# Latent attention in a two-block transformer: one gate's products move from an own stage into the attention steps

## Chip, cores, metric

The kernel runs on one core of a Trainium2 chip. The metric is the device time of one execution in microseconds. The time before is the median of 3 runs, 2642.93 us (2642.85 to 2646.84).

## The reference, cut to what matters

The program computes two blocks, one behind the other, on 512 tokens of 1024 channels. The change touches only the second, which has two hybrid layers (DEPTH 2). Each adds a gated linear recurrence and a latent attention of 8 heads:

```python
proj = h @ w_in
x_lru, q_down, kv_down, k_rope, gate_a, gate_b = jnp.split(proj, IN_SPLIT_POINTS, axis=-1)
y_a = rg_lru(causal_depthwise_conv(x_lru, conv_w, conv_b), ...)
y_b = mla(q_down, kv_down, k_rope, ...)
y = jax.nn.sigmoid(gate_a) * y_a + jax.nn.sigmoid(gate_b) * y_b
x = x + g_m * (y @ w_out)
# in rg_lru
r = jax.nn.sigmoid(xb @ w_a + b_a)
i = jax.nn.sigmoid(xb @ w_x + b_x)
log_a = -LRU_C * r * jax.nn.softplus(-a_param)
a = jnp.where(reset, 0.0, jnp.exp(log_a))
mult = jnp.where(reset, 1.0, jnp.sqrt(-jnp.expm1(2.0 * log_a)))
b_in = xf * i * mult            # h[t] = a[t] * h[t-1] + b_in[t]
```

Attention is causal; it is computed in blocks of 128 queries, with keys of 128 + 64 (rotary) dimensions.

## The kernel before, in words

Activations lie transposed: channels on the 128 partitions, 512 tokens along a row, so that 1024 channels are KD = 8 tiles. A dense product takes its weights through a ring of three places (RING = 3). A slot is 1 MB of weights, giving two output tiles of 128 channels; `slot` issues 48 matmuls for it (8 k-tiles, 2 output tiles, and `three` products of the high and low halves x_hi, x_lo, w_hi, w_lo). For each slot SP loads w_raw (`load_slot`), ACT copies it to w_hi (`split_hi`, L1026), and DVE writes w_lo in the raw weights' place (`split_lo`, L1503). Both are done two slots ahead (`split_ahead`). `slot_done` counts slots finished by TensorE, and gives the place free for the next load. Each engine works strictly in its own written order; semaphores join them.

A hybrid layer is a list of stages (`_STAGES`): xlru (4 slots), gate_b (4), qkv (2), gate_a (4), out2 (4), and the feed-forward stages.

The gate stage is the ten slots of gate_b, qkv and gate_a. In front of each of its first eight slots TensorE does two full-precision products for one tile t of the recurrence (L855, L856, banks 4 to 7). ACT takes the sigmoids (L1260, L1261) and `tanh(decay4 * r)` (L1263); DVE (`lru_a`) makes 2T / (1 + T) with a reciprocal (L1990), the decay, and its square's complement; ACT takes the root (L1267, `lru_root`); DVE (`lru_b`) multiplies the input by root and gate and runs the scan (L2010). The last product of the latents' squares (L860, L861) stands ahead of slot 8. Its roots (`latent_roots`), and DVE's norms and rope of the latents, are done beside slots 8 and 9; `latents_ready` lets the attention begin. All twenty output tiles of the stage are evicted by ACT (L1296).

The attention then works pair by pair of heads. `proj2` makes nine projections for a pair (L875, L878 and L881, banks 0 and 1 in turn), evicted by ACT (`proj_take`, L1308); `rope2` turns the rotary part on DVE. Then come 32 steps i, eight for each pair, q = i % 4 being the query block. In step i TensorE issues the scores of step i + 2 (L893, L894, the mask L895), up to two projections of the next pair (`ahead`), at q = 0 the product with the values of the head that is finished (`values2`, L904, bank 7), and the transposes of the weights (L926), for which it waits for DVE's scaling (`weights2`, L2052 and L2055). DVE takes the maxima (`max2`, L2046), and ACT exponentials (`exps2`, L1316) and copies of the transposes (L1331). `head2` on DVE gates a finished head (L2060), adds the recurrence (L2062), and splits the sum into x_hi and x_lo (L1463, L1465), over the layer's input, which is no longer needed. Before the steps, DVE multiplies the recurrence by gate_a (L2068), 8 tiles. Then the out2 product follows (`products`), whose first slots have been loaded and split before.

POOL only issues loads of modulation weights (`load_columns`) and, in the first block, adds and subtracts spectra (L526, L528).

## Time and profile before

| | |
|---|---|
| median of 3 runs | 2642.93 us |
| the profiled execution | 2643.06 us |
| its span in the profile | 2641.2 us |
| TensorE, matmuls | 2517.8 us busy, 95% |
| VectorE (DVE) | 1698.4 us, 64% |
| ScalarE (ACT) | 966.5 us, 37% |
| GpSimd (POOL) | 103.3 us, 4% |
| mean granted TensorE clock | 0.973 of full speed |

Both hybrid layers have the same form. In the first, the gate stage runs from about 1255 to 1380 us and the attention steps to 1505; in the second from 1965 to 2090 and to 2216. A granted clock of 1.00 is 2.4 GHz, 0.50 is 1.2 GHz; a mean between them is a mixture over the stretch.

### The profile page before, as it was taken

The numbers are of one execution on the slowest core, as the hardware profiler recorded it, in microseconds if no ns is written. First come the engines' busy times: TensorE is split into PE (matmuls) and PEld (weight loads), VectorE is DVE, ScalarE is ACT, GpSimd is POOL, SyncE is SP. The second block draws the span as 40 slices with busy tenths as digits, with TensorE's granted clock in tenths as the row PEclk, the third lists the DMA queues.
The fourth block names the chain that finished last, engine by engine and source line by source line (L and its number), as shares of the span: only waits on it lengthen the run. The fifth ranks groups of instructions, "written<-read, shape, count | busy, mean of one in ns | idle before, by whom it ended". The sixth has DMA issues, their size and how long they took to land.

```text
span 2641.2 us, 27017 instructions
## 1 busy us (share of the span) xinstructions
PE 2517.8 (95%) x10690; PEld 1923.6 (73%) x10690; DVE 1698.4 (64%) x2154; ACT 966.5 (37%) x1274; POOL 103.3 (4%) x186
## 2 busy tenths in 40 slices
PE   7998869999998999999999999999999999999997
PEld 4884338788887788887774578888877646788886
DVE  7886587865656855668985585555699755733334
ACT  4324334422424422333654342222346543422221
POOL 0111000000000000000000000000000000000000
PEclk9998779999999999999999899999999999999998
DMA  7461002455552454553221025554522210223222
GB/s 281 153 232 40 16 16 104 133 178 188 181 171 88 138 180 168 176 167 112 89 81 46 25 96 167 170 182 153 178 103 83 68 36 33 84 97 98 96 91 77
DMA packets 66423, 315.36 MB, mean 119 GB/s; under 512 B 7127, under 2 KB 12631, under 8 KB 45304
## 3 DMA queue, kind: packets, MB, share of 16 engines
q1 hardware_dynamic: 41240, 222.39, 24.4%
q0 software_dynamic: 25056, 91.24, 10.6%
q8 instruction: 85, 1.39, 0.2%
q14 instruction: 42, 0.34, 0.0%
HBM read 311.50 MB, written 2.10 MB: 119 GB/s over the span
## 4 chain that ended last, share of the span: by engine, by line
PE 84%; DVE 11%; ACT 1%; issue 1%; DMA 1%; SPq 0%; DVEq 0%; ACTq 0%
PE psum L556 24%; PE psum L557 23%; PE psum L558 23%; PE psum L875 2%; DVE rstd L1354 1%; DVE squares L1402 1%; PE psum L894 1%; DVE x_lo L1397 1%; PE psum L689 1%; PE psum L904 1%; PE psum L748 1%; PE psum L893 1%; DVE w_lo L1503 1%; DMA big<-in_ada_first 1%; PE psum L926 1%
## 5 line engine op out<-in xcount | busy, mean ns | idle before, releaser
L556 PE MATMUL psum<-x_hi,w_hi 128*128 128x512 f32 x1968 | 782.8, 398 | 15.8 <-DVE squares L1452 10.7
L557 PE MATMUL psum<-x_lo,w_hi 128*128 128x512 f32 x1968 | 768.0, 390 | 0.0
L558 PE MATMUL psum<-x_hi,w_lo 128*128 128x512 f32 x1968 | 767.9, 390 | 0.0
L1503 DVE TENSOR_TENSOR w_lo<-w_raw,w_hi 128x2048 fp32r<-128x2048 f32 (+1 forms) x192 | 418.8, 2181 | 340.4 <-ACT w_hi L1026 338.0
L1026 ACT ACTIVATE w_hi<-w_raw 128x2048 fp32r<-128x2048 f32 (+1 forms) x192 | 350.5, 1826 | 527.2 <-DMA w_raw<-in_w 526.9
L556 PEld LDWEIGHTS psum<-x_hi,w_hi 128*128 128x128 f32 x1968 | 370.9, 188 | 109.8 <-issue 22.5
L557 PEld LDWEIGHTS psum<-x_lo,w_hi 128*128 128x128 f32 x1968 | 370.9, 188 | 78.7 <-issue 5.3
L558 PEld LDWEIGHTS psum<-x_hi,w_lo 128*128 128x128 f32 x1968 | 370.5, 188 | 78.4
L556 PE MATMUL psum<-hidden_hi,w_hi 128*128 128x512 f32 x912 | 356.4, 391 | 0.0
L558 PE MATMUL psum<-hidden_hi,w_lo 128*128 128x512 f32 x912 | 354.9, 389 | 0.0
L557 PE MATMUL psum<-hidden_lo,w_hi 128*128 128x512 f32 x912 | 354.8, 389 | 0.0
L1540 DVE CUSTOM_DVE_ANT_0 ada_w<-ada_w,cond_row,vec 128x1024 f32<-128x1024 f32 x164 | 210.7, 1285 | 14.0 <-DMA ada_w<-in_ada 7.1
L557 PEld LDWEIGHTS psum<-hidden_lo,w_hi 128*128 128x128 f32 x912 | 171.2, 188 | 36.1 <-issue 0.7
L556 PEld LDWEIGHTS psum<-hidden_hi,w_hi 128*128 128x128 f32 x912 | 171.2, 188 | 36.0 <-DVE hidden_lo L1423 0.5
L558 PEld LDWEIGHTS psum<-hidden_hi,w_lo 128*128 128x128 f32 x912 | 171.2, 188 | 35.8
L519 POOL DMA_DIRECT2D ada_w<-in_ada x164 | 86.8, 530 | 1686.9 <-DVE mods L1540 1135.8
L1586 DVE TENSOR_TENSOR t<-psum,staging 128x512 f32<-128x512 f32 x42 | 29.0, 691 | 101.4 <-ACT staging L1090 101.4
L1594 DVE SCALAR_TENSOR_TENSOR residual<-psum,mods,residual 128x512 f32<-128x512 f32 x64 | 47.9, 749 | 57.9 <-PE psum L558 57.9
L1090 ACT ACTIVATE staging<-psum 128x512 f32<-128x512 f32 x42 | 25.1, 597 | 164.0 <-PE psum L558 164.0
L2046 DVE TENSOR_REDUCE cols<-psum 128x1 f32<-128x128 f32 (+1 forms) x64 | 31.4, 491 | 78.8 <-PE psum L895 77.9
L1576 DVE TENSOR_TENSOR t<-staging 128x512 f32<-128x512 f32 x64 | 44.3, 692 | 54.3 <-ACT staging L1081 51.8
L989 ACT ACTIVATE squares<-residual 128x512 f32<-128x512 f32 x49 | 30.8, 628 | 122.1 <-DVE residual L1594 82.3
(387 smaller groups left out, 2565.5 us busy)
## 6 DMA issues: line engine op xcount, KB each, us to landing
w_raw<-in_w SPq DMA_DIRECT2D x160, 1024.0 KB, 4.9
ada_w<-in_ada POOLq DMA_DIRECT2D x164, 512.0 KB, 4.0
w_raw<-in_w SPq DMA_DIRECT2D x32, 704.0 KB, 4.1
big<-in_ada_first SPq DMA_DIRECT2D x12, 768.0 KB, 14.2
big<-in_ada POOLq DMA_DIRECT2D x10, 512.0 KB, 5.7
extra<-in_w_uq SPq DMA_DIRECT2D x8, 384.0 KB, 3.1
residual<-in_xT SPq DMA_DIRECT2D x2, 1024.0 KB, 9.6
cond_row<-in_c_row SPq DMA_DIRECT2D x4, 512.0 KB, 5.7
```

Source lines behind the costliest of these rows:

```text
L519: eng.dma_start(place_of_n, a["ada%d" % layer][m - LATE_AT if layer == 0 else m]).then_inc(loaded.sem, 16)
L556: mm(o, w_h, x_h, start=first, stop=False)
L557: mm(o, w_h, x_l, start=False, stop=False)
L558: return mm(o, w_l, x_h, start=False, stop=last)
L875: ins = mm(B(count % 2), w_q[:, k, o * P:(o + 1) * P], big[:, 24 + k, :], start=k == 0, stop=k == 1)
L989: act(sq[:, m % 2, :] if m else t1[:], h[:, m, :], ACT.Square).then_inc(part_squared.sem, 1)
L1026: act(wh[:, r, 0:st.floats], raw[:, r, 0:st.floats], ACT.Copy).then_inc(w_hi_ready.sem, 1)
L1503: v.tensor_tensor(wl[:, r, 0:n], raw[:, r, 0:n], wh[:, r, 0:n].bitcast(f32), ALU.subtract).then_inc(w_split.sem, 1)
L1540: me.count(v.tensor_tensor_reduce(at_n, at_n, cond_row[:], 1.0, V("ada_b%d" % layer, m), ALU.mult, ALU.add, mods[:, layer % 2, m:m + 1]).t ...
L1576: used(v.tensor_tensor(t1[:], staging[:, q % 2, :], staging[:, q % 2, :], ALU.mult), q, wait=True)
L1594: me.count(v.scalar_tensor_tensor(h[:, s, :], B(2 * r), mods[:, buf, col + s:col + s + 1], h[:, s, :], ALU.mult, ALU.add).then_inc(taken.s ...
L2046: me.count(v.reduce_max(negmax[:, c:c + 1], B(2 + c, (q + 1) * P), AX, negate=True).then_inc(S("negmax2").sem, 1), S("negmax2"))
```

## The change

- The order of the stages becomes xlru, qkv, gate_b; gate_a is no stage of its own any more. Its 192 matmuls are cut into 24 parts of 8 (`gate_part`), one in each of the attention steps 0 to 23, three parts to an output tile, in bank 1. ACT takes tanh of each finished tile (`gate_take`), and DVE multiplies it into the recurrence (`gated`).
- All sigmoids of the layer become tanh of half the argument; the missing (1 + tanh) is added where the gate is multiplied, and the factors of one half sit in scales.
- The recurrence goes by two tiles in each of the first four slots, over four buffers for each of its intermediate results. The decay is an Exp on ACT; 1 - decay = (decay + 1) * tanh(half the exponent) replaces the reciprocal. The product of root and input is done by POOL. The order on ACT is four gate activations, two Exp, two Tanh, then the two roots of the pair before.
- The projections of pairs 1 to 3 use bank 0 alone (pair 0: banks 0 and 7), spread over steps 2 to 7 of a pair, partly after the gate part.
- As gate_a needs x_hi and x_lo up to step 23, `head2` only gates and adds; `head_split` splits heads 0 to 6 in steps 25 to 31, one in each, and head 7 at the end. The weights of gate slots 2 and 3 and of out2 slots 0 and 1 are split in steps 2, 8, 14 and 20, and SP's loads of them stand between those of the projections' weights.

```diff
-    _STAGES += [("xlru", 4, 8, 2), ("gate_b", 4, 8, 2), ("qkv", 2, 8, 2), ("gate_a", 4, 8, 2),
+    _STAGES += [("xlru", 4, 8, 2), ("qkv", 2, 8, 2), ("gate_b", 4, 8, 2), ("gate_a", 4, 8, 2),
...
+        self.outs = {"k": 4, "v": 6, "gateup": 1, "down": 0, "out2": 0, "gate_a": 0}.get(name, mt)
...
+        tanh_of = [big[:, 16 + n, :] for n in range(4)]
+        gate_in = [big[:, 20 + n, :] for n in range(4)]
+        decay_of = [big[:, 28 + n, :] for n in range(4)]
+        gate_of = (big[:, 16, :], big[:, 17, :])
+        gate_parts = 3 * KD
...
+            return 7 if pair == 0 and o % 2 else 0
...
-        ahead = {2: (0, 1), 3: (2, 3), 4: (4, 5), 5: (6, 7), 6: (8,)}
+        ahead = {2: (0, 1), 3: (2, None), 4: (3, 4), 5: (5, None), 6: (6, 7), 7: (8, None)}
...
-                for st in hybrid[l][:4]:
-                    load_stage(st, 3 if st is hybrid[l][0] else 0)
-                load_slot(hybrid[l][4], 0)
-                load_slot(hybrid[l][4], 1)
-                for pair in range(HEADS2 // 2):
+                load_stage(hybrid[l][0], 3)
+                load_stage(hybrid[l][1])
+                load_stage(hybrid[l][2])
...
+                load_slot(gate, 0)
+                load_slot(gate, 1)
+                load_pair(0)
+                load_slot(gate, 2)
+                load_pair(1)
+                load_slot(gate, 3)
+                load_pair(2)
+                load_slot(out2, 0)
+                load_pair(3)
+                load_slot(out2, 1)
+                load_stage(out2, 2)
...
+                for t in range(KD):
+                    eng.wait_ge(S("m_ready").sem, KD * l + t + 1)
+                    b = extra[:, t % 4, :]
+                    me.count(g.tensor_tensor(b, b, big[:, t, :], ALU.mult).then_inc(S("input_scaled").sem, 1), S("input_scaled"))
+
+            load_columns(stages[5:13])
+            lru_inputs(0)
+            load_columns(stages[13:])
+            lru_inputs(1)
...
+                gates = [(st, s) for st in hybrid[l][1:3] for s in range(st.slots)]
...
+                    if n < KD // 2:
+                        for t in (2 * n, 2 * n + 1):
...
+                                eng.wait_ge(S("gates_read").sem, KD * l + t - 1)
+                            mm(B(bank), LRU_W[:, t, :], big[:, t, :], start=True, stop=True)
+                            mm(B(bank + 1), LRU_W[:, 8 + t, :], big[:, t, :], start=True, stop=True).then_inc(S("gates_out").sem, 1)
+                    if n == KD // 2:
+                        eng.wait_ge(S("gates_read").sem, KD * (l + 1))
...
-                    if count >= 2:
-                        eng.wait_ge(S("proj_evacuated").sem, count - 1)
+                    bank = proj_bank(pair, o)
+                    if count:
+                        eng.wait_ge(S("proj_evacuated").sem, count if pair else max(0, count - 1))
...
+                        if o == 0:
+                            eng.wait_ge(w_split.sem, g + 1)
+                        eng.wait_ge(S("gate_read").sem, KD * l + m)
+                    for i in range(KD * part, KD * part + KD):
+                        k, which = i // 3, i % 3
+                        w = slice((2 * k + o) * P, (2 * k + o + 1) * P)
+                        ins = mm(B(1), (wl if which == 2 else wh)[:, g % RING, w], (xl if which == 1 else xh)[:, k, :],
+                                 start=i == 0, stop=i == 3 * KD - 1)
+                    if part == 2:
+                        ins.then_inc(slot_done.sem if o else S("gate_half").sem, 1)
...
+                    now, late = ahead.get(i % 8, (None, None)) if pair + 1 < HEADS2 // 2 else (None, None)
                     if i + 2 < steps2:
                         scores2(i + 2)
-                    if pair + 1 < HEADS2 // 2:
-                        for o in ahead.get(i % 8, ()):
-                            proj2(pair + 1, o)
+                    if now is not None:
+                        proj2(pair + 1, now)
                     if i and q == 0:
                         values2(i // 4 - 1)
+                    if i < gate_parts:
+                        gate_part(i)
+                    if late is not None:
+                        proj2(pair + 1, late)
...
+                eng.wait_ge(S("gate_read").sem, KD * (l + 1))
...
-                    me.count(act(tanh_of[t % 2], B(bank), ACT.Sigmoid, bias=V("ba%d" % l, t)).then_inc(me.done.sem, 1), me.done)
-                    act(big[:, 29 + t % 2, :], B(bank + 1), ACT.Sigmoid, bias=V("bx%d" % l, t)).then_inc(S("gates_read").sem, 1)
-                    eng.wait_ge(*me.own())
-                    act(tanh_of[t % 2], tanh_of[t % 2], ACT.Tanh, scale=decay4[:, n:n + 1]).then_inc(S("tanh_ready").sem, 1)
+                    if t >= 4:
+                        eng.wait_ge(S("scanned").sem, n - 3)
+                    act(tanh_of[t % 4], B(bank), ACT.Tanh, bias=half_bias[:, 8 * l + t:8 * l + t + 1], scale=0.5).then_inc(S("gate_tanh").sem, 1)
+                    act(gate_in[t % 4], B(bank + 1), ACT.Tanh, bias=half_bias[:, 16 + 8 * l + t:17 + 8 * l + t], scale=0.5).then_inc(S("gates_read").sem, 1)
+
+                def lru_decay(t):
+                    n = KD * l + t
+                    eng.wait_ge(S("gate_tanh").sem, n + 1)
+                    act(decay_of[t % 4], tanh_of[t % 4], ACT.Exp, bias=decay_exp[:, n:n + 1], scale=decay_exp[:, n:n + 1]).then_inc(S("decay_ready").sem, 1)
+                    eng.wait_ge(S("decay_ready").sem, n + 1)
+                    act(tanh_of[t % 4], tanh_of[t % 4], ACT.Tanh, bias=decay2[:, n:n + 1], scale=decay2[:, n:n + 1]).then_inc(S("tanh_ready").sem, 1)
 
...
+                    eng.wait_ge(evacuated.sem, hybrid[l][2].evac0)
+                    eng.wait_ge(staging_used.sem, hybrid[l][0].staged0 + KD)
...
+                        lru_gates(2 * n + 1)
+                        lru_decay(2 * n)
+                        lru_decay(2 * n + 1)
+                    if n == KD // 2:
+                        latent_roots()
+                    if 1 <= n <= KD // 2:
+                        lru_root(2 * n - 2)
+                        lru_root(2 * n - 1)
+                    if n == KD // 2 - 1:
+                        latent_squares()
...
-                    if o == 0 and pair == 1:
-                        eng.wait_ge(S("gates_used").sem, KD * (l + 1))
...
+                    if m % 2:
+                        eng.wait_ge(slot_done.sem, g + 1)
+                    else:
+                        eng.wait_ge(S("gate_half").sem, KD // 2 * l + m // 2 + 1)
+                    if m >= 2:
+                        eng.wait_ge(S("gated").sem, KD * l + m - 1)
+                    act(gate_of[m % 2], B(1), ACT.Tanh, scale=0.5).then_inc(S("gate_read").sem, 1)
...
+                    if i < gate_parts and i % 3 == 2:
+                    if i < gate_parts and i % 6 == 2:
+                        split_hi(hybrid[l][3].slot0 + 2 + i // 6)
...
+            me.count(v.tensor_scalar(decay2[:, :], decay4[:, :], 0.5, None, ALU.mult).then_inc(me.done.sem, 1), me.done)
+            me.count(v.tensor_scalar(decay_exp[:, :], decay4[:, :], -1.0, None, ALU.mult).then_inc(me.done.sem, 1), me.done)
+            me.count(v.tensor_scalar(half_bias[:, :], V("ba0", 0, 32), 0.5, None, ALU.mult).then_inc(me.done.sem, 1), me.done)
...
-                    me.count(v.tensor_scalar(t1[:], r, 1.0, None, ALU.add).then_inc(me.done.sem, 1), me.done)
-                    me.count(v.reciprocal(t1[:], t1[:]).then_inc(me.done.sem, 1), me.done)
-                    eng.wait_ge(*me.own())
-                    me.count(v.scalar_tensor_tensor(extra[:, 3, :], r, 2.0, t1[:], ALU.mult, ALU.mult).then_inc(S("tanh_used").sem, 1), S("tanh_used"))
-                    me.count(v.tensor_tensor(extra[:, 3, :], extra[:, 3, :], small[:, 7, :], ALU.max).then_inc(me.done.sem, 1), me.done)
-                    me.count(v.tensor_scalar(decay_of(t), extra[:, 3, :], -1.0, 1.0, ALU.mult, ALU.add).then_inc(me.done.sem, 1), me.done)
-                    me.count(v.scalar_tensor_tensor(extra[:, 1 + t % 2, :], extra[:, 3, :], -2.0, extra[:, 3, :],
-                                                                ALU.add, ALU.mult).then_inc(S("m2_ready").sem, 1), S("m2_ready"))
+                    me.count(v.scalar_tensor_tensor(t1[:], decay_of[t % 4], 1.0, tanh_of[t % 4], ALU.add, ALU.mult).then_inc(me.done.sem, 1), me.done)
+                    eng.wait_ge(*me.own())
+                    me.count(v.tensor_tensor(t1[:], t1[:], small[:, 7, :], ALU.max).then_inc(me.done.sem, 1), me.done)
+                    me.count(v.tensor_scalar(decay_of[t % 4], t1[:], -1.0, 1.0, ALU.mult, ALU.add).then_inc(me.done.sem, 1), me.done)
+                    me.count(v.scalar_tensor_tensor(extra[:, t % 4, :], t1[:], -2.0, t1[:], ALU.add, ALU.mult).then_inc(S("m2_ready").sem, 1), S("m2_ready"))
...
-                    eng.wait_ge(S("m_ready").sem, KD * l + t + 1)
-                    b = extra[:, 1 + t % 2, :]
-                    me.count(v.tensor_tensor(b, b, big[:, t, :], ALU.mult).then_inc(me.done.sem, 1), me.done)
-                    eng.wait_ge(*me.own())
-                    me.count(v.tensor_tensor(b, b, big[:, 29 + t % 2, :], ALU.mult).then_inc(S("in_gate_used").sem, 1), S("in_gate_used"))
-                    eng.wait_ge(*me.own())
-                    me.count(v.tensor_tensor_scan(big[:, t, :], decay_of(t), b, 0.0, ALU.mult, ALU.add).then_inc(me.done.sem, 1), me.done)
+                    eng.wait_ge(S("input_scaled").sem, KD * l + t + 1)
+                    b = extra[:, t % 4, :]
+                    me.count(v.scalar_tensor_tensor(b, gate_in[t % 4], 1.0, b, ALU.add, ALU.mult).then_inc(me.done.sem, 1), me.done)
+                    me.count(v.tensor_tensor_scan(big[:, t, :], decay_of[t % 4], b, 0.0, ALU.mult, ALU.add).then_inc(S("scanned").sem, 1), S("scanned"))
...
+                    if n < KD // 2:
+                        lru_a(2 * n)
+                        lru_a(2 * n + 1)
+                    if 1 <= n <= KD // 2:
+                        lru_b(2 * n - 2)
+                        lru_b(2 * n - 1)
+                    if n <= KD // 2:
                         split_ahead(*gate)
...
-                split_ahead(*gates[KD])
-                split_ahead(*gates[KD + 1])
+                split_ahead(*gates[KD // 2 + 1])
...
-                    me.count(v.tensor_tensor(t1[:], B(7), big[:, 8 + hd, :], ALU.mult).then_inc(S("head2").sem, 1), S("head2"))
-                    eng.wait_ge(*me.own())
-                    me.count(v.tensor_tensor(t1[:], t1[:], big[:, hd, :], ALU.add).then_inc(me.done.sem, 1), me.done)
-                    eng.wait_ge(*me.own())
-                    split(xh[:, hd, :], xl[:, hd, :], t1[:])
+                    me.count(v.scalar_tensor_tensor(t1[:], big[:, 8 + hd, :], 1.0, B(7), ALU.add, ALU.mult).then_inc(S("head2").sem, 1), S("head2"))
+                    eng.wait_ge(*me.own())
+                    me.count(v.tensor_tensor(big[:, hd, :], t1[:], big[:, hd, :], ALU.add).then_inc(me.done.sem, 1), me.done)
+                    eng.wait_ge(*me.own())
+
+                def gated(m):
+                    eng.wait_ge(S("gate_read").sem, KD * l + m + 1)
+                    me.count(v.scalar_tensor_tensor(big[:, m, :], gate_of[m % 2], 1.0, big[:, m, :], ALU.add, ALU.mult).then_inc(S("gated").sem, 1), S("gated"))
+                    eng.wait_ge(*me.own())
+
+                def head_split(hd):
+                    eng.wait_ge(slot_done.sem, hybrid[l][4].slot0)
+                    split(xh[:, hd, :], xl[:, hd, :], big[:, hd, :])
-                for t in range(KD):
-                    me.count(v.tensor_tensor(big[:, t, :], big[:, t, :], big[:, 16 + t, :], ALU.mult).then_inc(S("gates_used").sem, 1), S("gates_used"))
-                    eng.wait_ge(*me.own())
+                    if 3 <= i <= gate_parts and i % 3 == 0:
+                        gated(i // 3 - 1)
+                    if i < gate_parts and i % 6 == 2:
+                        split_lo(hybrid[l][3].slot0 + 2 + i // 6)
+                    if i > gate_parts:
+                        head_split(i - gate_parts - 1)
+                head_split(HEADS2 - 1)
```

## Rows read from the trace of the kernel before

**Rows 1.** The page's chain that ended last, by engine

```profile
PE 84%; DVE 11%; ACT 1%; issue 1%; DMA 1%; SPq 0%; DVEq 0%; ACTq 0%
```

**Rows 2.** Busy time by stage; stretch, length, engines' busy us (instructions), granted clock

```profile
1965.00:2091.00 126.00, 125.26 (x518) 96.92 (x516) 115.17 (x106) 74.36 (x86) 0.00 (x0) 1.00 0.27 89
2102.00:2190.00 88.00, 84.83 (x305) 42.82 (x306) 47.31 (x112) 37.46 (x104) 0.00 (x0) 0.98 0.11 35
1390.00:1478.00 88.00, 84.78 (x312) 43.29 (x311) 47.66 (x113) 38.85 (x107) 0.00 (x0) 1.00 0.11 35
2190.00:2211.00 21.00, 16.78 (x61) 8.58 (x59) 11.95 (x28) 6.49 (x20) 0.00 (x0) 0.91 0.00 1
1478.00:1501.00 23.00, 18.94 (x62) 9.81 (x60) 11.97 (x28) 6.83 (x21) 0.00 (x0) 0.77 0.00 0
```

**Rows 3.** Chain, second layer's gate stage: start us, us, what

```profile
1977.37 0.86 PE psum L855 x2
...
1978.23 0.86 PE psum L856 x2
...
1990.02 0.86 PE psum L855 x2
...
2090.26 1.33 issue
```

**Rows 4.** TensorE's timeline in the steps: start, us, line, idle before

```profile
2124.99 0.44 PE L926 MATMUL psum<-ident,big 128*128 128x128 f32 x2 [0.28 <-DVE big L2055]
...
2134.53 0.23 PE L895 MATMUL psum<-causal_b,ident_b 128*128 128x128 bf16 x1
...
2135.93 0.44 PE L926 MATMUL psum<-ident,squares 128*128 128x128 f32 x2 [1.17 <-DVE squares L2055]
```

**Rows 5.** Chain after head 5: start us, us, what

```profile
2193.44 0.44 DVE x_hi L1463
...
2193.90 0.70 DVE x_lo L1465
...
2194.82 0.36 DVE big L2055
...
2195.21 0.70 DVE cols L2046
```

**Rows 6.** Busy time where the granted clock fell, columns as in rows 2

```profile
2166.00:2170.00 4.00, 4.00 (x6) 1.57 (x6) 0.99 (x4) 0.85 (x3) 0.00 (x0) 0.57 0.00 0
2196.00:2202.00 6.00, 5.86 (x21) 3.14 (x21) 2.34 (x8) 2.65 (x9) 0.00 (x0) 0.72 0.01 3
1483.00:1491.00 8.00, 7.75 (x23) 4.33 (x23) 3.29 (x10) 2.95 (x9) 0.00 (x0) 0.57 0.00 0
```

**Rows 7.** Groups in the second layer's gate stage: count, busy us, mean ns, idle

```profile
L1990 DVE RECIPROCAL t<-t 128x512 f32<-128x512 f32 x8 | 26.8, 3352 | 0.3
...
L1503 DVE TENSOR_TENSOR w_lo<-w_raw,w_hi 128x2048 fp32r<-128x2048 f32 x11 | 25.2, 2292 | 0.5
...
L1026 ACT ACTIVATE w_hi<-w_raw 128x2048 fp32r<-128x2048 f32 x10 | 19.1, 1906 | 4.4 <-DMA w_raw<-in_w 4.4
...
L1296 ACT ACTIVATE big<-psum 128x512 f32<-128x512 f32 x20 | 10.9, 594 | 42.6 <-PE psum L558 42.6
...
L2010 DVE TENSOR_TENSOR_SCAN big<-big,extra 128x512 f32<-128x512 f32 x4 | 4.9, 1225 | 0.1
```

**Rows 8.** TensorE's timeline, the last head's product

```profile
2211.33 4.63 PE L904 MATMUL psum<-extra,big 128*128 128x512 f32 x8 [0.69 <-ACT extra L1331]
```

**Rows 9.** POOL's additions in the first block: ns min/median/max

```profile
L526 POOL TENSOR_TENSOR ring_f<-ring_f,big x4: 1265/1470/1680, 234.9 to 268.5; 128x512 f32<-128x512 f32 x4
```

**Rows 10.** ACT's timeline: tanh after sigmoid, and before the first exponential

```profile
1968.93 0.68 ACT L1261 ACTIVATE big<-psum,vec 128x512 f32<-128x512 f32 x1
...
1969.50 0.72 ACT L1263 ACTIVATE big<-big,lru_decay 128x512 f32<-128x512 f32 x1
...
2101.79 1.28 ACT L1316 ACT_TABLE_LOAD   x1
```

93 lines of the change are left out of this document (38 added, 55 removed).

## The prediction

> **What bounds the kernel now.** I began with the page's chain by engine: TensorE carries 84% of it and VectorE 11% [rows 1]. So a gain must come from stretches in which TensorE stands still or runs at a reduced clock. The table by stage (second hybrid layer, then the first) shows where those are [rows 2]. In the gate stage TensorE is busy 125.26 of 126 us at granted clock 1.00: nothing is to be had there. In the attention loop, over the six heads in which gate work will be added, it is busy 84.83 of 88 us (84.78 of 88 in the first layer), and in the last pair of heads 16.78 of 21 us (18.94 of 23, at clock 0.77). DVE is busy in 115.17 of the 126 us of the gate stage but in only about half of the loop.
>
> **What moves.** The eight output tiles of gate_a are 4 slots of 48 matmuls. Two successive LRU products start 12.65 us apart, with two pairs of 0.86 us in between [rows 3]; so a slot is 12.65 - 1.72 = 10.93 us, or 0.228 us a matmul, and passing from the full f32 products to the split ones and back costs nothing that shows. The gate stage loses 4 x 10.93 = 43.7 us, and the loop gains 24 parts of 8 x 0.228 = 1.82 us = 43.7 us. TensorE's own work is unchanged. The whole question is which waits the 24 parts fill, and which waits the rest of the change makes.
>
> **Waits filled in steps 0 to 23.** After a finished head DVE gates it, adds it, and splits it, then scales the next step's exponentials, and TensorE waits with its transposes: 1.17 us after heads 1, 3 and 5, 0.28 us after heads 0, 2 and 4, where a projection fills some of it [rows 4]. In steps 0 to 23 these are two long and three short ones per layer (the wait for head 5 falls in step 25), 3.2 us, the 88 - 84.8 of the table. The wait is counted from the modelled end of the mask product (2134.53 + 0.23), while in a dense run the next product starts 0.06 us after that one's start, so each wait costs 0.17 more: 2 x 1.34 + 3 x 0.45 = 4.0 us per layer. The gate part stands between the head's product and the transposes, and 1.82 exceeds 1.34; moreover DVE's work there falls by the split (0.44 + 0.70) [rows 5]. I take all 4.0 as gone, 8.0 us for both layers. In the second layer the clock fell to its lower level after such waits: 0.57 over the 4 us from 2166 is 4 x 0.43 = 1.7 us of lost full-speed time [rows 6]; with no waits ahead of it this goes too (the first layer had none in these steps). Gain: 9.7 us.
>
> What these steps take on in exchange: DVE has 4 weight splits of 2.29, 8 gatings of about 0.7 and no head split; ACT has 4 weight copies of 1.91 and 8 tanh of 0.72 [rows 7, 10]. DVE and ACT are each busy about half of the loop, the scores run two steps ahead of the transposes, and the worst step (step 20: rope, head and weight split together, about 8 us of DVE) has a TensorE step of over 7 us beside it and another behind. I charge nothing; without the two steps of lead it would be up to 1 us at each of four splits in each layer. The projections after pair 0 use bank 0 alone, so each waits for the eviction of the one before. The second one of a step has the gate part between (1.82 against an eviction of 0.59 [rows 7]), the first one has the transposes and the next scores: nothing. SP's queue: the loads of gate slots 2 and 3 and of two output slots now stand between the loads of the pairs' weights; each waits for a slot that is done before (steps 5, 11) or together with the projections that the pair load waits for (steps 7, 15). Nothing.
>
> **The last pair, steps 24 to 31.** No gate part is left there, and x_hi and x_lo can only be overwritten once gate_a is done, so seven of the eight splits of a head come here, one a step: 0.44 + 0.70 + semaphores = 1.19 us in front of the next step's scaling, where before there was one per four steps. I follow DVE from the end of head 5's product at 2191.9 us, with its durations [rows 5]: the head's two operations 1.5, the scaling 0.6 (from the end of x_lo to that of the scaling), the maximum up to 0.7, the split 1.19. The transposes of steps 25 to 31 then wait 0.1, 1.4, 0.6, 0 (28), 1.3, 2.3 and 1.6 us, and the last head's product starts at 2212.05, against 2211.33 now [rows 8]. So from product to product this takes 22.4 us, where the second layer took 21.67 (with 1.7 us lost to the clock) and the first 23.3 (with 3.4 lost) [rows 6]: +0.7 and -0.9 at full clock. But the new loop waits some 8 us of 22, more than now (5 to 6), and each such stretch was followed by the lower clock in both layers, so I add about 1.5 us per layer; it is less than the 1.7 to 3.4 seen because half of it falls into DVE's waits. Sum for the last pairs: +0.7 - 0.9 + 3.0 = +2.8 us, between -0.2 (no fall) and +7 (the 3.4 in both).
>
> **The gate stage.** Six slots, eight tiles of the recurrence in the first four. TensorE needs 2 x 1.72 + 10.93 = 14.4 us a slot. DVE has per tile four operations of at most 0.70 before the root [rows 5], and another 0.7 and the scan's 1.23 behind it, 4.7 us, where the reciprocal that goes took 3.35 alone [rows 7]; thus 9.4 + 2.3 (weights) = 11.7 of 14.4. ACT has ten activations of at most 0.72 (7.2), two table loads of 1.28 (2.6) [rows 10], the weight copy (1.9) and two evictions (1.2): 12.9 of 14.4 at most. Each has a slot of lead, because weights are split two slots ahead and banks alternate. Both fit. The tight place is the end: the latents' norms, which the projections wait for, now follow the last two tiles. Counted from the first LRU product (0): slot 3 ends at 57.4, the sums of squares at 60.0; ACT's two roots of the latents, a further two for tiles 6 and 7, to 62.8; POOL's products; DVE's two tiles to about 69, a weight split to 71.2, two reciprocals, three scalings and a rope, 12.1, to 83.3. TensorE ends slot 5 at 81.9, and starts 1.33 us later because of the evictions, as now [rows 3], at 83.2. So the two arrive together. I charge 0.5 us per layer, between 0 and 2.
>
> The product that moves to POOL (eight 128x512 products per layer) has its row in the mirrored spectra: 1265 to 1680 ns for the same form [rows 9], against 0.70 on DVE [rows 5]. It lies beside DVE's work for the tiles after, except for tiles 6 and 7, where the 1.3 is in the sum above.
> The Trainium skill (SBUF - State Buffer, "Who interferes with whom") says that a VectorE instruction with two SBUF inputs and a GpSimd instruction that reads SBUF exclude one another, the later one blocking fully; the spread of 1265 to 1680 ns in rows 9 would agree. By that rule each of the 8 products would hold up DVE by up to one POOL duration: 8 x 1.27 = 10 us per layer, of which DVE's idle 2.7 us per slot would take most, and the entry would be about 1.3 later.
>
> Three small products on the setup columns on DVE (under 0.2 us each) lie where DVE later waits for the first modulation: nothing.
>
> **The sum.** -8.0 - 1.7 + 2.8 + 1.0 = -5.9 us. The profiled execution took 2643.06 us (span 2641.2 and 1.9 around it), 0.13 from the median of 2642.93. 2643.1 - 5.9 = 2637.2 us. A difference of 0.2% (5.3 us) is about the least that can be told from none; the forecast lies at this edge.
>
> **The rivals.**
> First, the clock stays up or falls where DVE sets the pace. Then the last pairs cost nothing and the full 9.7 counts: 2643.1 - 9.7 - 0.2 + 0.5 = 2634. For it: nothing says that a wait of 1.4 must be followed by the lower clock; three of the four waits of 1.17 in steps 0 to 23 were not. Against: both layers show it in the last pair. 0.17.
> Second, the gain is handed back in the last pair: a head split in each step makes DVE the bound, and the lower clock comes in both windows there and reaches the scores and the product of head 6: +7 instead of +2.8, and 1 more at the entry: 2642. 0.20.
> Third, slower: the recurrence no longer fits into six slots. The point from which it decides is small: with ACT at 12.9 and the chain root, POOL, DVE, scan, ACT (the tile four further on may not overwrite before the scan) within two slots, 1.5 us more in each slot make ACT the bound; then every further us counts four times, and the latents come late by it. With POOL's product and DVE excluding one another, 1.3 us per tile in that chain, the entry would be 3 to 6 us late per layer: 2637 + 6 to 12 = 2643 to 2649. Against it: DVE has 2.7 us of air per slot. 0.10.
> Fourth, table switches. Now a tanh follows a sigmoid without a load, but the exponentials are preceded by a load of 1.28 [rows 10]; no row shows exp and tanh behind one another. If they needed different tables, each of the 8 evictions of a gate tile would add 2 x 1.28 us on ACT and hold the next projection's bank by about 1 us: 16 us for both layers, 2653. The Trainium skill (ScalarE: Activation LUTs, "Table sets: the hidden batching unit") lists tanh in the set of exp, and by that no load would come; no row here shows it. 0.05.
>
> **Chances.** Forecast 0.48 (own range 2634 to 2641, about half of it on either side of the edge), rivals 0.17, 0.20, 0.10, 0.05. Faster by over 0.2% (under 2637.6): 0.26 + 0.17 + 0.02 = 0.45. Within 0.2% (2637.6 to 2648.2): 0.22 + 0.18 + 0.06 = 0.46, slower 0.09. The range of 2631 to 2645 leaves out the fourth rival, half of the third, and the ends.
>
> **What would show it.** Right: gate stage shorter by 43.7 us per layer at clock 1.00, no wait of the transposes for DVE's scaling in steps 0 to 23, clock 1.00 there; waits of 1 to 2 us in steps 26 to 31. Wrong: ACT_TABLE_LOAD within the loop; ACT waiting for the scan; TensorE's first projection waiting for the rope of the latents; a projection waiting for an eviction; a gate part that takes more than 1.82 us.

## The result, and the profile after

The changed kernel is slower: 2653.43 us (median of 6 runs, 2647.14 to 2654.02) against 2642.89 us (6 runs, 2635.24 to 2646.84), a ratio of 1.0035 with a 95% interval of 1.0023 to 1.0047. Its profiled execution took 2653.55 us with a span of 2651.7 us, 10.5 us more than that of before. The forecast was 2637.2 us, with a range up to 2645.

The page's chain by engine, which answers to [rows 1], already says where to look: TensorE carries less of it, VectorE and ScalarE more.

```profile
PE 82%; DVE 12%; ACT 3%; issue 1%; DMA 1%; SPq 0%; POOL 0%; DVEq 0%; ACTq 0%
```

The stages again, in the columns of [rows 2]: second layer's gate stage, its loop, its last pair, the four us behind the last head's product; then the first layer's loop and last pair.

```profile
1972.00:2054.00 82.00, 81.25 (x326) 60.75 (x324) 73.86 (x76) 58.90 (x74) 11.77 (x8) 1.00 0.25 85
2055.00:2195.00 140.00, 135.86 (x520) 81.94 (x519) 60.02 (x118) 51.18 (x122) 0.00 (x0) 1.00 0.13 44
2196.00:2222.00 26.00, 19.56 (x63) 9.96 (x62) 18.45 (x39) 6.89 (x21) 0.00 (x0) 0.76 0.09 36
2222.00:2226.00 4.00, 3.98 (x6) 2.18 (x7) 0.00 (x0) 3.27 (x3) 0.00 (x0) 0.50 0.02 4
...
1337.00:1477.00 140.00, 135.85 (x520) 81.84 (x518) 59.87 (x118) 51.34 (x122) 0.00 (x0) 1.00 0.13 44
1478.00:1505.00 27.00, 21.04 (x62) 10.67 (x61) 18.45 (x39) 6.30 (x20) 0.00 (x0) 0.78 0.08 33
```

The gate stage is as dense as it was. In the loop TensorE still stands still for 4.1 of 140 us, although the gate parts were to fill its waits. In the last pair VectorE is busy for 18.45 us instead of 11.95, and the granted clock is 0.76 instead of 0.91 [rows 2].

To add this up I cut TensorE's timeline at the starts of the same instructions in every kernel: the first recurrence product, the first projection (here L911), the mask of step 26, the last head's product, and the output stage's first matmul. "Loop" is from the first projection to the mask of step 26, "pair" from there to the last head's product. All in us, first layer / second layer:

```
                      gate stage      loop            pair          product to output
before                127.07/127.03   96.15/97.84     23.53/21.90   3.73/4.29
after                 83.38/83.38     141.24/141.22   27.75/25.99   4.28/4.29
difference            -43.69/-43.65   +45.09/+43.38   +4.22/+4.09   +0.55/0.00
```

With -0.97 ahead of the first recurrence product, +1.65 between the layers and -0.2 behind them, this is the +10.5 of the span. The loop holds 43.7 us of moved matmuls per layer, and 1.7 us that the clock cost before in the second layer is gone. So apart from both, each loop grew by 1.4 us where 4.0 less was forecast.

What TensorE waits for in the second layer's loop (second line: the first projection, as before the change):

```profile
PE psum L982 <- DVE squares L2127: 3.8, 4, 1.4
PE psum L911 <- DVE big L1552: 1.6, 1, 1.6
```

Four waits for VectorE's scaling of the exponentials, one behind each weight split. The chain through the second of them (start us, us, what) shows how it is made:

```profile
2110.72 1.86 PE psum L955 x8
...
2113.11 1.91 ACT w_hi L1083
2115.02 0.03 issue
2115.05 0.02 DVEq L1578
2115.07 0.04 issue
2115.12 2.29 DVE w_lo L1579
...
2117.52 0.36 DVE squares L2127
```

The gate part ends, ScalarE takes the tile and only then copies the weights; VectorE stands idle for 2.87 us waiting for that copy, takes 2.29 us for w_lo, and only then scales the exponentials that TensorE needs. The four pieces are in series because of where the two halves of the split stand in their engines' order, and not because either engine is full.

In the last pair TensorE's timeline (columns as in [rows 4]) had these waits for VectorE before the change:

```profile
2195.23 0.44 PE L926 MATMUL psum<-ident,big 128*128 128x128 f32 x2 [1.17 <-DVE big L2055]
...
2207.62 0.44 PE L926 MATMUL psum<-ident,big 128*128 128x128 f32 x2 [1.17 <-DVE big L2055]
2209.00 0.55 PE L926 MATMUL psum<-ident,squares 128*128 128x128 f32 x3 [0.94 <-DVE squares L2055]
2209.99 0.66 PE L926 MATMUL psum<-ident,big 128*128 128x128 f32 x4 [0.45 <-DVE big L2055]
```

and has these after it:

```profile
2203.35 0.90 PE L982 MATMUL psum<-ident,big 128*128 128x128 f32 x3 [1.48 <-DVE big L2127]
...
2215.74 0.44 PE L982 MATMUL psum<-ident,big 128*128 128x128 f32 x2 [1.16 <-DVE big L2127]
2218.31 0.90 PE L982 MATMUL psum<-ident,squares 128*128 128x128 f32 x3 [2.13 <-DVE squares L2127]
2220.21 1.12 PE L982 MATMUL psum<-ident,big 128*128 128x128 f32 x4 [1.00 <-DVE big L2127]
```

### The profile page after: what moved, and what is told of

Read it like the earlier page. It is cut to its first block, busy times and chain, and to the rows that moved or that the text cites. A ratio compares the mean times of both kernels' runs of the same rounds, so it can differ in the third digit from the quotient of the medians.

```text
span 2651.7 us, 27028 instructions
## 1 busy us (share of the span) xinstructions
PE 2519.4 (95%) x10690; PEld 1922.3 (72%) x10690; DVE 1640.4 (62%) x2109; ACT 955.4 (36%) x1272; POOL 127.2 (5%) x202
## 4 chain that ended last, share of the span: by engine, by line
PE 82%; DVE 12%; ACT 3%; issue 1%; DMA 1%; SPq 0%; POOL 0%; DVEq 0%; ACTq 0%
PE psum L589 22%; PE psum L590 21%; PE psum L591 21%; PE psum L955 3%; DVE w_lo L1579 2%; PE psum L940 2%; PE psum L930 1%; PE psum L911 1%; DVE rstd L1430 1%; DVE squares L1478 1%; DVE x_lo L1473 1%; PE psum L929 1%; PE psum L722 1%; PE psum L781 1%; ACT w_hi L1083 1%
## 5 line engine op out<-in xcount | busy, mean ns | idle before, releaser
L589 PE MATMUL psum<-x_hi,w_hi 128*128 128x512 f32 x1840 | 729.9, 397 | 16.1 <-DVE squares L1528 10.8
L591 PE MATMUL psum<-x_hi,w_lo 128*128 128x512 f32 x1840 | 718.3, 390 | 0.0
L590 PE MATMUL psum<-x_lo,w_hi 128*128 128x512 f32 x1840 | 718.3, 390 | 0.0
L589 PEld LDWEIGHTS psum<-x_hi,w_hi 128*128 128x128 f32 x1840 | 347.1, 189 | 104.4 <-issue 20.7
L591 PEld LDWEIGHTS psum<-x_hi,w_lo 128*128 128x128 f32 x1840 | 346.4, 188 | 73.2
L590 PEld LDWEIGHTS psum<-x_lo,w_hi 128*128 128x128 f32 x1840 | 347.1, 189 | 71.8 <-issue 3.4
```

Source lines behind the costliest of these rows:

```text
L589: mm(o, w_h, x_h, start=first, stop=False)
L590: mm(o, w_h, x_l, start=False, stop=False)
L591: return mm(o, w_l, x_h, start=False, stop=last)
```

## The experiments

Each kernel is the changed one with the edit shown, unless its text says otherwise, and its ratio is to the kernel before the change, measured beside it. In the expectations "mask of step 24" and "mask of step 26" are one place: the mask of step 26 is issued in step 24. Loop and pair are cut as above. The stretch ahead of the first recurrence product is the same code in all of them and took 1245.5 to 1254.7 us in the profiled executions, without a cause that I looked for; so stretches are compared first, and whole times with their intervals. "From the recurrence on" is the span from its first product to the end: 1387.0 us before the change, 1398.4 after.

**The changed kernel again, on the chip of the later runs.**

> The changed kernel once more, beside the runs above, so that they stand against it on one chip. 1.002 to 1.005 of the kernel before, as in its first comparison; the loop to the mask of step 26 at 141.2 us, the last pair at 26 to 28 us, of which the clock costs 6 us. What would speak against the reading so far is a last pair that keeps the clock at 1.00 with its waits in place.

Measured: 2648.65 us, ratio 1.0031 (1.0019 to 1.0042); loops 141.24/141.25, pairs 27.74/25.33 (the second below the expected 26 to 28), with the clock at 0.77 and 0.82. The stretch between the layers was 458.8 us here, so the +1.65 there in the first trace is variation and not an effect of the change.

**Weight splits without their work.**

```diff
-                        split_hi(hybrid[l][3].slot0 + 2 + i // 6)
+                        split_hi(hybrid[l][3].slot0 + 2 + i // 6, 64)
...
-                        split_lo(hybrid[l][3].slot0 + 2 + i // 6)
+                        split_lo(hybrid[l][3].slot0 + 2 + i // 6, 64)
```

(64 is the number of columns; the products that would read the missing low parts read the high parts)

> The four splits of weights inside each layer's attention loop are cut from 2048 columns to 64 on both engines. This leaves out part of the computation: the high parts of two gate slots and of the first two output slots keep old values beyond column 64, and their low parts are not used (the product reads the high part in their place), with the same matmuls. Theory A (the splits, charged at nothing in the prediction, sit in the chain gate part, taking of the gate, w_hi, w_lo, weights of the next step): each layer's loop from its first projection to the mask of step 24 shrinks by 4 to 5 us, from 141.2 to 136.5 to 137, and the waits of 1 us and more behind the weights in the steps after 2, 8, 14 and 20 go; whole kernel 2644 to 2646. Theory B (the loop is longer because it has more work on all engines, and no one stall decides): under 1.5 us per layer, 2650 to 2653. The last pair should not move under either by more than 0.5 us apart from its clock.

Measured: loops 136.54/136.55, 4.7 us less in each layer; pairs 27.80/24.60; 2638.56 us, ratio 0.9989 (0.9976 to 1.0002), from the recurrence on 1385.6. The loops fall as theory A has it, and all four waits are gone. The whole kernel fell by more than the forecast, partly by variation in the parts ahead. The splits cost 4.7 us per layer. Whether by their amount or their place, this run can't say.

**The same work, elsewhere.** The whole splits at the ends of two successive steps, and then in quarters over four steps:

```diff
                     if i < gate_parts and i % 3 == 2:
                         gate_take(i // 3)
-                    if i < gate_parts and i % 6 == 2:
-                        split_hi(hybrid[l][3].slot0 + 2 + i // 6)
...
                         exps2(n + 2)
+                    if i < gate_parts and i % 6 == 2:
+                        split_hi(hybrid[l][3].slot0 + 2 + i // 6)
...
-                    if i < gate_parts and i % 6 == 2:
+                    if i <= gate_parts and i % 6 == 3:
                         split_lo(hybrid[l][3].slot0 + 2 + i // 6)
```

> The four weight splits of a layer's loop stay whole, but ScalarE makes its part at the end of its step, behind the exponential, and VectorE its part one step later, at its end. Theory A1 (order: the price is the serial wait of VectorE for ScalarE's part while the weights of the next step stand behind it): half or more of the 4.8 us per layer comes back, loop to mask 24 at 138 to 139 us. Theory A2 (load: 1.9 us on ScalarE and 2.3 us on VectorE are more than a step has to spare wherever they stand): under 1 us per layer comes back, 140.5 to 142.

> Each weight split of the loop is cut in four quarters of 512 columns, one per step on ScalarE behind the exponential and one on VectorE a step later; about 0.5 us and 0.6 us each in place of 1.9 and 2.3 us. If a step has less than 1 us to spare on either engine (theory A2) this brings what moving whole splits does not: 3 to 4.5 us per layer, loop to mask 24 at 137 to 138.5 us, whole kernel 2645 to 2648. If the order alone was the price (A1) it stands equal to moving the whole splits. If neither (theory B), within 1 us of the changed kernel.

Measured: loops 136.52/136.52 with whole splits one step apart, 136.55/136.54 with quarters; 2639.31 and 2639.48 us, ratios 1.0003 (0.9989 to 1.0017) and 1.0000 (0.9985 to 1.0015). The pairs stay long, 26.94/26.84 and 27.26/27.33, since the heads' splits are still in them. Not half of the 4.7 us came back, but all of it, and quarters bring nothing more. With whole splits one step apart, TensorE is busy all the time and waits only for the first projections:

```profile
2044.40:2180.90 136.50, 136.18 (x522) 82.74 (x522) 60.24 (x118) 51.94 (x124) 0.00 (x0) 1.00 0.14 46
```

VectorE's 60.24 us and ScalarE's 51.94 us of work are what they were in the changed kernel's loop (60.22 and 51.94). So the price was the order alone (A1), and the load (A2) costs nothing. w_lo still stands ahead of a step's scaling; what is gone is its wait for w_hi.

**The heads' splits behind the last step.**

```diff
-                    if i > gate_parts:
-                        head_split(i - gate_parts - 1)
+                for hd in range(HEADS2 - 1):
+                    head_split(hd)
                 head2(HEADS2 - 1)
                 head_split(HEADS2 - 1)
```

> The splits of heads 0 to 6, one in each of steps 25 to 31, are moved behind the last step's weights on VectorE; nothing else changes. Theory A (those splits of 1.2 us each delay the weights of the last pair's steps, on which TensorE waits): from the mask of step 26 to the last head's product 27.75 and 25.99 us shrink by 3.5 to 6 us in each layer, and the output stage starts without a new wait, since one split takes 1.2 us and TensorE spends 1.37 us on a tile of it; whole kernel 2643 to 2647. Theory B (the last pair is late because the work before it pushed its exponentials and turned copies back, not because of the splits): less than 1 us per layer. Theory C: the gain in the pair comes back as a wait for the splits in the output stage: the sum from mask 26 to the output stage's first slot end stays within 1 us.

Measured: 2626.92 us, ratio 0.9957 (0.9937 to 0.9977); from the recurrence on 1379.0. The pairs take 18.18/18.64 us, 9.6 and 7.4 less, more than even theory A asked, and the whole time lies far below the expected 2643 to 2647; the loops are unchanged at 141.24/141.23. Product to output takes 3.87/4.26, about as before the change (3.73/4.29), so no wait comes back there (theory C), and behind the output stage's start TensorE waits only 0.3 us once for an x_lo, in the first layer; but the low clock is still there (0.56 and 0.50), since the same stretch takes 2.18 us at full clock (next run). The two pairs, first and second layer:

```profile
1470.30:1488.40 18.10, 15.67 (x63) 7.98 (x62) 11.87 (x28) 6.98 (x20) 0.00 (x0) 1.00 0.12 50
2175.80:2194.40 18.60, 16.43 (x63) 8.41 (x62) 12.30 (x29) 6.99 (x21) 0.00 (x0) 0.93 0.12 50
```

TensorE's waits in the second layer's pair fell from 5.8 us to 1.4 (0.29 and 1.10), which is less than the 7.4 gained: the rest is the clock, 1.00 and 0.93 instead of 0.78 and 0.76.

**More matmuls in the pair that is too long.** To separate stall and clock, all splits stay and TensorE gets something to do while it waits:

```diff
+                    if i >= 26:
+                        g = hybrid[l][4].slot0
+                        ...
+                        for k in range(5):
+                            mm(B(1), wh[:, g % RING, 0:P], wh[:, g % RING, 0:T], start=True, stop=True)
                     eng.wait_ge(S("weights2").sem, n + 1)
```

> The changed kernel with all its splits where they are, but with five matmuls of 512 columns (1.1 us at the full clock) more in each of steps 26 to 31, ahead of the wait for the step's weights; their product is overwritten and enters nothing. More work in the very stretch that is too long. Theory A (over half of the excess of the last pair is the granted clock, which falls because TensorE waits for the splits): the granted clock stays at 1.00 there, the low periods of 12.7 and 12.3 us between mask 26 and the last product shrink below 3 us, and the pair takes 21 to 24 us in place of 27.75 and 25.99. Theory B (the clock follows something else, the stalls alone decide): the added 6.8 us come on top where a step's wait is shorter than 1.1 us, and the pair takes 27 to 31 us.

Measured: 2639.43 us, ratio 0.9998 (0.9986 to 1.0010). With 30 useless matmuls more per layer the pairs take 23.89/23.89 us, and from product to output 2.18/2.18 instead of 4.28/4.29. The second layer's pair and what follows:

```profile
2187.00:2211.00 24.00, 22.80 (x93) 13.18 (x92) 18.46 (x39) 6.86 (x20) 0.00 (x0) 1.00 0.10 40
2211.00:2213.40 2.40, 2.33 (x9) 1.54 (x10) 0.00 (x0) 2.37 (x4) 0.00 (x0) 1.00 0.00 0
```

VectorE does the same 18.46 us. So with every split in place and the clock at 1.00 the pair takes 23.9 us at most (some of the added matmuls may stand in steps that had no wait); the low clock cost the changed kernel at least 3.9 and 2.1 us in the pairs of its first trace and 2.1 behind each. (With the same splits the second layer's pair took 24.6 to 26.0 us in four traces, so the 2.1 varies; the filled pairs are alike.) Theory A holds for the clock. Its "over half" isn't settled inside the pair: against late heads' 18.2, of 9.6 us in the first layer at most 5.7 are stall and at least 3.9 clock. TensorE's busy time for the same matmuls (21.16 us in the changed kernel, 15.71 with late heads) puts the clock at up to 5.4.

**The same filling in the kernel before the change.**

> The kernel before the change, with the same five matmuls more in each of steps 26 to 31 that enter nothing. It asks whether the lost clock of the last pair was there already, as a price that the change could have removed. From the mask of step 26 to the last product the kernel before takes 23.53 and 21.90 us, of which the low clock costs 5.2 and 2.0, and from there to the output stage 3.7 and 4.3. Theory A (the waits bring the clock down in that kernel too): no low period in the pair and behind it, 19 to 22 us in each layer plus 2.2 behind the product; the 6.8 us of added matmuls bring the kernel 2 to 8 us. Theory B (the pair's waits are shorter than the filling, and the clock would have stayed with a little more work): the pair grows by 2 us or more in each layer, and the kernel is level or slower.

Measured: pairs 25.37/25.44, up by 1.84 and 3.54, and from product to output 2.18/2.18, down by 1.55 and 2.11; ratio 0.9990 (0.9974 to 1.0005). The clock is 0.93 in both pairs and 1.00 behind the product. This is theory B as far as the pair goes: its waits were shorter than the filling, and what the product's clock gave back leaves +1.7 us over both layers, inside the interval. In these two kernels the 6.8 us of filling paid where a pair had 5.9 and 5.8 us of waits for VectorE, and not where it had 3.3 and 3.7.

**Both repairs together.**

> Both repairs together: the weight splits' two halves at the ends of two successive steps, and the heads' splits behind the last step's weights. If the two prices are independent, the loop from the first projection to the mask of step 26 takes 136.5 us, as with the moved weight splits alone, and the last pair to its product 18 to 19 us, as with the late heads alone: 9 us less than late heads alone in the whole kernel's two layers, so 2617 to 2620 with the same first 1250 us, ratio to the kernel before 0.990 to 0.993. If they are not (a pair that is reached earlier meets later exponentials), the last pair takes 20 us or more.

Measured: loops 136.55/136.53 and pairs 18.64/18.18, as if independent, and product to output 4.29/2.18; 2624.29 us, ratio 0.9948 (0.9932 to 0.9965). From the recurrence on this is 1368.3, 10.7 less than late heads alone, a little more than the 9 expected. Whole time and ratio missed their ranges (2617 to 2620, 0.990 to 0.993), since those were counted from a sample whose first 1250 us were among the shortest. The low clock is not gone for good: in the first layer it is 0.94 in the pair and 0.50 behind it, 1.1 and 2.1 us.

**The gate's matmuls over all 32 steps.**

```diff
-        gate_parts = 3 * KD
+        gate_parts = 4 * KD
...
-                    m, part = n // 3, n % 3
+                    m, part = n // 4, n % 4
...
-                    for i in range(KD * part, KD * part + KD):
+                    for i in range(6 * part, 6 * part + 6):
```

(with it: a tile taken at i % 4 == 3 and gated a step later, the weight splits in quarters, all heads' splits behind the last step)

> The gate's matmuls are dealt out over all 32 steps, six in each in place of eight in 24, a tile every four steps; the weight splits go by quarters and the heads' splits stand behind the last step. The same matmuls in all. Theory A (the waits that can be filled lie evenly in all steps): from the first projection to the last head's product 154.7 us at most, that is what moved weight splits and late heads should give together, and down to 152. Theory B (the waits of the last pair are below 0.3 us a step once no split stands there, and six matmuls in the earlier steps leave a third of the waits there open): 155 to 157. The clock should stay up in the last pair under both.

Measured: 125.50 + 26.85 and 125.49 + 26.85, that is 152.35 from the first projection to the last head's product in both layers, against 155.2 and 154.7 with both repairs. Theory A, near its lower end; the clock is 1.00 throughout, and product to output takes 2.18. 2617.64 us, ratio 0.9923 (0.9907 to 0.9940). But between the layers it took 466.2 us instead of 460.9, and the waits of TensorE there name the reason:

```profile
PE psum L653 <- DVE t L1502: 7.1, 2, 4.9
PE psum L589 <- DVE squares L1536: 3.8, 2, 2.1
```

L653 is the product that sums the squares behind the output stage. VectorE comes to that stage with a gating, eight heads' splits and, in layer 1, a reciprocal of 3.35 us in front of it.

**That reciprocal moved to where VectorE waits.**

```diff
+                if l == 0:
+                    eng.wait_ge(S("first_root").sem, 1)
+                    me.count(v.reciprocal(first_root, first_root).then_inc(me.done.sem, 1), me.done)
+                    eng.wait_ge(*me.own())
                 rope2(0)
```

> The kernel with its gate matmuls over all 32 steps, and in layer 1 the reciprocal of the first norm's root (3.35 us on VectorE, until now behind the last head's split, ahead of the output stage's work) moved to the start of the attention loop, where VectorE waits 5.1 us for the first projections. In that kernel TensorE waits 7.1 us for the sums behind layer 1's output stage (4.9 and 2.2), against 3.5 us where the heads' splits start earlier, and the stretch from layer 1's output stage to layer 2's recurrence takes 466.2 us against 460.9. Theory A (VectorE reaches the output stage late by its queue, and the reciprocal is part of it): the waits fall to 3.5 us or below, the stretch to 459 to 462 us, the whole kernel by 4 to 7 us. Theory B (the sums are late for the weights' splits and the adds of that stage itself, which catch up anyway): within 1.5 us.

Measured: the wait for the sums falls from 7.1 to 2.9 us, the stretch between the layers to 460.5, from the recurrence on 1366.8 to 1360.5 us, all as theory A has it. 2612.66 us, ratio 0.9899 (0.9884 to 0.9913): 28 us below the kernel before in the same comparison, and 36 below the changed one.

```profile
PE psum L653 <- DVE t L1502: 2.9, 1, 2.9
```

**GpSimd's product back on VectorE.**

```diff
-                    eng.wait_ge(S("input_scaled").sem, KD * l + t + 1)
+                    eng.wait_ge(S("m_ready").sem, KD * l + t + 1)
                     b = extra[:, t % 4, :]
+                    me.count(v.tensor_tensor(b, b, big[:, t, :], ALU.mult).then_inc(me.done.sem, 1), me.done)
+                    eng.wait_ge(*me.own())
```

> The product of the recurrence's input with the root is made by VectorE again in place of GpSimd, everything else as changed. If GpSimd's product and what it does to VectorE's operations beside it are hidden in the six slots, from the first recurrence matmul to the first projection 83.4 us stay within 0.2 us, and TENSOR_SCALAR of line 2072 falls from 1.40 us to under 0.6 us where it stood beside the product. If the exclusion is on the path, this stage shortens by 1 us or more.

Measured, in a single execution (2645.61 us): gate stage 83.29/83.16 instead of 83.38, so hidden, within 0.2 us. VectorE's groups in the first layer's gate stage, changed kernel first:

```profile
L2073 DVE SCALAR_TENSOR_TENSOR extra<-t 128x512 f32<-128x512 f32 x8 | 8.8, 1095 | 0.0
L2079 DVE SCALAR_TENSOR_TENSOR extra<-big,extra 128x512 f32<-128x512 f32 x8 | 6.6, 827 | 1.4 <-POOL extra L563 1.2
L2072 DVE TENSOR_SCALAR big<-t 128x512 f32<-128x512 f32 x8 | 6.3, 794 | 0.3
```

and with the product on VectorE:

```profile
L2077 DVE TENSOR_TENSOR extra<-extra,big 128x512 f32<-128x512 f32 x8 | 5.5, 692 | 0.4
L2079 DVE SCALAR_TENSOR_TENSOR extra<-big,extra 128x512 f32<-128x512 f32 x8 | 5.5, 692 | 0.3
...
L2071 DVE SCALAR_TENSOR_TENSOR extra<-t 128x512 f32<-128x512 f32 x8 | 5.5, 684 | 0.0
L2070 DVE TENSOR_SCALAR big<-t 128x512 f32<-128x512 f32 x8 | 3.4, 427 | 0.3
```

Beside GpSimd's eight products (1304 to 1589 ns each) VectorE's three operations take 0.41, 0.37 and 0.14 us more on average, 0.91 per product, where the product itself would take 0.69. Moving it to GpSimd costs VectorE more time than it saves. It costs the kernel nothing, since that stage is TensorE's.
This agrees with the Trainium skill (SBUF — State Buffer, "Who interferes with whom") in that a VectorE instruction with two inputs in SBUF contends with a GpSimd instruction that reads SBUF. Of the prediction's full block by one GpSimd product each time (median here 1508 ns), the mean shows about 0.6.

## Why the prediction was wrong, step by step

**What bounds the kernel, and what moves: right.** The gate stage lost 43.69 and 43.65 us, forecast 43.7, at clock 1.00. A gate part takes 1.86 us in the chain.

**Waits filled in steps 0 to 23: right in kind, 0.7 us a layer too large.** With the weight splits out of the way the loop takes 136.52 instead of 96.15 + 43.69 = 139.84, so 3.3 us were filled, and not 4.0. That is the 3.2 us of idle time that the table showed (88 - 84.8); the 0.17 per wait that I added for the modelled ends was not there. (The new waits do show such a term: the trace has 3.8 us for the four of them, the loop lost 4.7, and the other 0.9 stands in TensorE's busy time, 137.09 against 136.18 us for the same matmuls.) The 1.7 us of lost clock in the second layer came back as forecast.

**"I charge nothing" for the weight splits: the step that failed first.** It cost 4.7 us a layer, 9.4 in all, beyond even the bound of 4 a layer. I had compared busy shares ("about half of the loop") and a lead of two steps. Neither speaks of order. The scores run two steps ahead, but the scaling of step i + 1 stands behind w_lo on VectorE, w_lo waits for w_hi, and w_hi stands on ScalarE behind the taking of a tile that TensorE has only just finished. The sum was in my own numbers: 0.5 + 1.91 + 2.29 + 0.4 = 5.1 us from the end of a gate part to the end of the scaling, while in step 9 TensorE came to its transposes 4.1 us after that end (2117.93, less the wait of 1.26, less 2112.58). I had looked for the worst step by load (step 20), not for the longest series.

**The last pair: both terms too small.** Forecast +2.8, measured +8.3 (and 0.5 behind it). VectorE's path at full clock was put at 22.4 us; the filled pair took 23.9 at most, up to 1.3 a layer more, counted from the same instruction. The clock was put at 1.5 us a layer; against the filled pair it cost 3.9 and 2.1, and 2.1 more behind each product (before the change already 1.6 and 2.1 of that). The forecast's "some 8 us of 22" of waiting is close at full clock (23.9 less the 15.7 us that TensorE is busy is 8.2 at most); so the clock is the term that was sized worst. The bound of +7 "at 3.4 in both" was passed by 1.3. The second rival had this mechanism, with +7 for the pair, but not the splits in the loop.

**The gate stage's fit and its end: right.** Six slots held everything, and the entry came 0.2 us late (a wait of 1.56 us ahead of the first projection against 1.33 [rows 3]), where 0.5 was charged. The third rival's mechanism is visible (above) and hidden.

**No table switch: the fourth rival fell.** Its 2653 us is near the measured time, but for another reason. ScalarE's timeline in the first layer:

```profile
1258.81 0.70 ACT L1315 ACTIVATE big<-psum,lru_half_bias 128x512 f32<-128x512 f32 x1
1259.38 0.83 ACT L1320 ACTIVATE big<-big,lru_decay_exp 128x512 f32<-128x512 f32 x1
1260.24 0.82 ACT L1322 ACTIVATE big<-big,lru_decay_half 128x512 f32<-128x512 f32 x1
```

Tanh (L1315), exponential (L1320) and tanh (L1322) follow one another without a load, and the loop has none either. By the Trainium skill (ScalarE: Activation LUTs, "Table sets: the hidden batching unit") the two share a set, and the trace agrees.

**Added up:** the miss is 10.5 + 5.9 = 16.4 us. 9.4 are the weight splits, 5.5 the last pairs, 1.4 the filled waits, 0.6 behind the product and 1.65 between the layers, less 1.0 for the entry, 1.0 ahead of the recurrence and 0.2 at the end.

**The first rival came nearest to the idea, but by another sum.** It had 2634 us with the clock up and the pairs as they were (its sum charges 0.5 for the entry where the forecast charges 1.0). With both kinds of split elsewhere the kernel takes 2624.3 us, and the clock still cost 1.1 us in one pair and 2.1 behind it. Of the 18.7 us that this kernel gains from the recurrence on, 8.3 lie in the gate stages and loops, close to the 9.7 of the forecast; 8.6 lie in the pairs, which the rival put at nothing, and 1.6 behind the product. The pairs are shorter than before the change because no head's split stands in them any more and little clock is lost. Putting the heads' splits late in the kernel before the change might have brought part of this, in its loop too; no run tries it, so the 0.5% can't be put down to the gate's move alone. Spreading the gate over all 32 steps brings 0.8%, and with the early reciprocal 1.0%. In the changed kernel two groups of operations, placed in front of what TensorE waits for, turned the gain into a loss of 0.35%.

## What to carry to other kernels

When work is put beside a bound engine, don't ask how busy the helpers are, but which of its releases stands behind the new operation, and add up the series from the event that starts the new operation to that release; a producer and a consumer of the same buffer on two engines belong in different steps, each behind the release. Work that nobody needs before the next stage (the heads' splits, the reciprocal) goes behind the last release or into a wait that exists already, and then the wait that it causes downstream must be looked for too. Price a stall of TensorE as stall plus clock: here at least 3.9 and 2.1 us of clock in a pair, on top of at most 5.7 us of stall, and 2.1 us more in the product behind it.

## What the runs showed of the hardware that I had not expected

Thirty added matmuls per layer shortened the changed kernel, by 3.9 and 2.1 us in the pairs and 2.1 behind each, because the granted clock stayed at 1.00 where it had been 0.78 and 0.76. In the changed kernel no single wait in the pair was over 2.13 us, and TensorE worked between the waits; still the clock fell. With the heads' splits behind the last step, the same matmuls and waits for VectorE of 1.8 and 1.4 us it was 1.00 and 0.93 in the pairs, but 0.56 and 0.50 behind them. With the gate's matmuls among them (the kernel with the early reciprocal), TensorE being busy for 26.21 of 26.9 us, it was 1.00:

```profile
2158.30:2185.20 26.90, 26.21 (x112) 16.59 (x111) 14.28 (x31) 9.97 (x27) 0.00 (x0) 1.00 0.12 39
```

What exactly makes the clock fall these runs don't settle.
